# A weight stream stored as two half-chunks, so that its packets are 4096 bytes

### Which function is being tuned?

```
def trunk(x, p, bpool, bsc, bcf, pos0, P):
    h = x
    for i in range(DEPTH):                                   # DEPTH = 2
        f = swiglu(rmsnorm(h, g_f1_pre), w_f1_gate, w_f1_up, w_f1_down)   # 1024 -> 2816 -> 1024
        h = h + 0.5 * rmsnorm(f, g_f1_post)
        mo = mixer(rmsnorm(h, g_mix_pre), ...)               # one projection 1024 -> 6144, three branches
                                                             # (pooling, 3-tap and 31-tap convolution), gates, w_o
        h = h + rmsnorm(mo, g_mix_post)
        f = swiglu(rmsnorm(h, g_f2_pre), w_f2_gate, w_f2_up, w_f2_down)
        h = h + 0.5 * rmsnorm(f, g_f2_post)
        gate = sigmoid(rmsnorm(h, g_ple_pre) @ w_ple_gate)
        h = h + rmsnorm((p[i] @ w_ple_proj) * gate, g_ple_post)
    return rmsnorm(h, g_final), ...
```

### Which lines change?

The host writes each chunk as two halves, one after the other: first the left 1024 columns of all 128 rows, then the right 1024. The transfer reads both halves and puts them side by side, so that the chunk in the buffer is what it was. The number of transfers, their bytes, their order, their waits and all arithmetic stay.

```
@@ the sync engine's loop over chunks
-                sp.dma_start(chunk(c), stream[c]).then_inc(raw_in[SLOTS[c].at], 16)
+                sp.dma_start(chunk(c).rearrange("p (h w) -> p h w", h=2), stream[c].rearrange("h p w -> p h w")).then_inc(raw_in[SLOTS[c].at], 16)
@@ def _stream(i):
-    out = np.empty((NCHUNK, P, CW), np.float32)
+    out = np.empty((NCHUNK, 2, P, CW // 2), np.float32)
     bank_of = {q: _bank(i, j.L, j.ph, j.i) for q, j in enumerate(JOBS)}
     for c, row in enumerate(CHUNKS):
         for n, b in enumerate(row):
-            out[c, :, n * BANK:(n + 1) * BANK] = bank_of[b.q][b.k * P:(b.k + 1) * P]
+            half, first = divmod(n * BANK, CW // 2)
+            out[c, half, :, first:first + BANK] = bank_of[b.q][b.k * P:(b.k + 1) * P]
     return out
```

### Where does the old version spend its time?

The page is one execution under the profiler, slowest core; times in us unless marked ns, Lnnn a source line. Parts: engine busy times, 40 slices in busy tenths (PEclk is TensorE's granted clock), DMA queues, the critical chain, the costliest instruction groups (busy, mean ns, idle before and its releaser), DMA issues.

```text
span 710.1 us, 9535 instructions; the slowest of 8 cores (705.3 to 710.1 us)
## 1 busy us (share of the span) xinstructions
PE 605.8 (85%) x3207; PEld 329.7 (46%) x3207; DVE 210.1 (30%) x380; ACT 198.6 (28%) x288; POOL 73.1 (10%) x104
## 2 busy tenths in 40 slices
PE   2999989899899997766999776698978999787597
PEld 1666656765355643222664332263433563333165
DVE  3788877666611110000121000012511110000012
ACT  3677756364321121100221110022221111110021
POOL 0000000206720000000000000005640000000000
PEclk9999989899999999999999999999899999999999
DMA  8999999999999999999999999999999999999920
GB/s 244 329 336 335 326 332 334 335 335 337 333 315 332 342 341 339 317 336 341 340 335 329 335 333 335 335 335 332 340 337 311 339 338 341 339 318 342 335 99 16
DMA packets 32622, 225.56 MB, mean 318 GB/s; under 512 B 4544, under 2 KB 4672, under 8 KB 5696
## 3 DMA queue, kind: packets, MB, share of 16 engines
q1 hardware_dynamic: 32288, 223.41, 94.5%
q10 hardware_dynamic: 288, 1.54, 0.5%
HBM read 223.14 MB, written 1.80 MB: 317 GB/s over the span
## 4 chain that ended last, share of the span: by engine, by line
SPq 53%; DMA 21%; PE 17%; issue 3%; DVE 3%; POOL 2%; ACT 1%; DVEq 0%; POOLq 0%; ACTq 0%
SPq L323 52%; DMA raw<-in_stream 11%; DMA more<-in_stream 10%; PE ps L371 4%; PE ps L377 2%; PE ps L378 2%; PE ps L379 2%; PE ps L402 2%; PE ps L410 2%; DVE w_lo L644 2%; POOL prod L905 1%; PE ps L392 1%; ACT w_hi L489 1%; DVE cc L794 0%; SPq L315 0%
## 5 line engine op out<-in xcount | busy, mean ns | idle before, releaser
L371 PE MATMUL ps<-raw,xb 128*64 128x512 f32 x576 | 137.4, 609 | 19.7 <-DMA raw<-in_stream 18.7
L507 ACT ACTIVATE z<-ps,rms 128x512 f32<-128x512 f32 (+1 forms) x72 | 49.2, 684 | 237.9 <-PE ps L371 223.8
L644 DVE TENSOR_TENSOR w_lo<-raw,w_hi 128x2048 fp32r<-128x2048 f32 (+2 forms) x72 | 103.7, 1448 | 35.9 <-ACT w_hi L489 35.3
L392 PEld LDWEIGHTS ps<-fold,z 128*128 128x128 f32 x656 | 80.0, 193 | 57.4 <-issue 56.9
L489 ACT ACTIVATE w_hi<-raw 128x2048 fp32r<-128x2048 f32 (+1 forms) x44 | 82.5, 1876 | 51.4 <-DMA raw<-in_stream 38.3
L392 PE MATMUL ps<-fold,z 128*128 128x64 f32 x656 | 90.2, 282 | 0.4
L371 PE MATMUL ps<-more,xb 128*64 128x512 f32 x320 | 75.0, 600 | 12.4 <-DMA more<-in_stream 12.0
L371 PEld LDWEIGHTS ps<-raw,xb 128*64 128x64 f32 x576 | 39.4, 138 | 87.3 <-issue 85.3
L878 POOL TENSOR_TENSOR rms<-var,minus_half 64x1 f32<-64x1 f32 (+2 forms) x20 | 12.9, 644 | 576.3 <-DVE var L715 576.3
L377 PE MATMUL ps<-w_hi,xa 128*94 128x512 f32 x128 | 53.4, 417 | 17.6 <-DVE w_lo L644 17.6
L663 DVE TENSOR_TENSOR gs<-ps,sig 128x128 f32<-128x128 f32 (+1 forms) x44 | 13.5, 307 | 178.8 <-ACT sig L519 177.9
(11 more groups left out here) (107 smaller groups left out, 476.7 us busy)
## 6 DMA issues: line engine op xcount, KB each, us to landing
raw<-in_stream SPq DMA_DIRECT2D x150, 1024.0 KB, 33.2
more<-in_stream SPq DMA_DIRECT2D x60, 1024.0 KB, 34.7
hist<-in_hist SPq DMA_DIRECT2D x2, 752.0 KB, 31.3
out_states<-hist ACTq DMA_DIRECT2D x2, 752.0 KB, 11.8
pw<-in_pool_w SPq DMA_DIRECT2D x2, 256.0 KB, 30.0
h<-in_x SPq DMA_DIRECT2D x1, 376.0 KB, 3.6
pars<-in_par SPq DMA_DIRECT2D x1, 348.5 KB, 5.7
out_y<-fq SPq DMA_DIRECT2D x1, 256.0 KB, 2.9
```

The lines of the kernel that those rows point to most:

```text
L371: mm = pe.matmul(acc(b.q, slice(half, half + MAIN)), s, chunk(c, cols), start=b.k < 2, stop=b.k >= j.kt - 2, skip_group_check=True)
L392: mm = pe.matmul(fm(q)[:, k, :], z[:, q % 2, features], fold[:, :], start=True, stop=True)
L507: act.activation(z[rows, q % 2, :], acc(q, rows), ACT.Copy, scale=scale).then_inc(z_ready, 1)
L644: dve.tensor_tensor(w_lo[:, s % HOLD, cols], chunk(SPLIT[s], cols), w_hi[:, s % HOLD, cols].bitcast(F32), ALU.subtract).then_inc(lo_ready, ...
```

### How long did it take before?

| what | before |
|---|---|
| median of 3 runs | 715.65 us |
| the profiled execution's own time | 711.75 us |
| its span, slowest core | 710.1 us |
| spans of the 8 cores | 705.3 to 710.1 us |
| TensorE busy (matmul) | 605.8 us, 85% |
| VectorE, ScalarE, GpSimd busy | 210.1, 198.6, 73.1 us |
| moved by DMA | 225.56 MB, mean 318 GB/s, 32622 packets |

### What was predicted before the run?

The prediction took the full DMA engines to bound the kernel: time is bytes over rate plus a 35 us arithmetic tail. With the same bytes and no visible fixed packet cost, it expected 716 us, range 702 to 732.

### Did it help?

Run time went up by 1.7%.

The kernel became slower: 726.63 us, median of 4 runs (723.38 to 729.32), against 715.06 us for the kernel before in 4 runs (714.29 to 716.98). The ratio is 1.0173, with a 95% interval of 1.0137 to 1.021; 1.73% of 715.06 us is 12.4 us. The profiled execution's span grew from 710.1 to 721.7 us.

A forecast was written before the change was run, and what follows sets the result against it.

The forecast's parts named there:

- 0.36 for slower: Whole kernel: the chance given to a slower time, beside 0.30 for faster and 0.34 for within 0.3%.
- the case that the forecast called its expectation: Whole kernel: no change that matters, 716 us; chance 0.34 for within 0.3%.
- The stream is full and sets the end, with the last chunk's landing; the arithmetic behind it does not change.: DMA engines full from about 18 us to the last chunk's landing at 674.6 us, then 35 us of unchanged arithmetic.
- If a packet has no fixed cost that shows, two of 4096 bytes take the same 391 ns as one of 8192.: Stream's packets on each engine: 26,880 more packets add no time if no fixed cost shows; 391 ns per 8192 bytes.
- Issuing twice as many packets is no limit.: Issue of the stream's chunks: 0.66 us each, doubled 1.31 us, well under the 3.13 us a chunk takes.
- Five chunks in flight are enough, if the queue holds a fixed number of packets.: DMA queue: about ten chunks in flight would become five, still 16 us of work.
- The dip while two smaller transfers land, 0.5 us, may be a price per packet; a tenth of it for each chunk is 10 us, 726 us.: Rate dip as hist and pw land, 420 to 432 us: if a packet price, 10 us over 210 chunks; slower's chance 0.36.
- Halves lying closer together may be read at the best slices' rate, 342 GB/s.: Stream's reads from memory: 342 GB/s instead of 335, 2% of 657 us, giving 702 us; faster's chance 0.30.

### Why the forecast missed: packets have a price

The forecast was no change that matters, 716 us in a range of 702 to 732 us, with 0.36 for slower. The time was 726.63 us, a ratio of 1.0173 (1.0137 to 1.021). The range held it, but it was wide enough for either sign, and its upper end was not worked out from a row; the case that the forecast called its expectation did not come, and the largest chance, 0.36, stood beside it on slower.

The main cause is a fixed time that each packet takes of its DMA engine. The engines are full from 18 us until the chunk that TensorE waits for last is nearly in, before and after, so this time adds to the stream, and the stream sets the end. Worked out from times, for each engine's share of the added packets: the change added 26,880 packets, 1,680 for each of 16 engines, and cost 12.4 us, 7.4 ns each (5.8 to 8.9 by the interval of the ratio). Two halves lying 256 bytes apart in place of one row, at the same pitch, cost 13.6 us, 8.1 ns each. Packets of 2048 bytes added 5,040 for each engine and cost 40.0 us, 7.9 ns each. Three layouts and three sizes give one price, 7 to 8 ns.

The packets' own records show it directly. The trace holds the time and the size of every packet, and one time is by far the commonest for each size: 309 ns for 8192 bytes, 229 for 6016, 159 for 4096 and 84 for 2048. These four lie on one line, 9 ns plus 37.5 ns for each 1024 bytes. What the mean has beyond the commonest did not grow with the number of packets: for 8192 bytes it is 82 ns in one packet, 82 ns in two and 74 ns in four (means of 391, 200 and 103 ns, between 100 and 650 us on the slowest core).

The steps of the forecast, each in a few words:

- "The stream is full and sets the end, with the last chunk's landing; the arithmetic behind it does not change." Right in what it was used for, misread in one point: the chunk at the end of the chain is the 205th of 210, and five more land behind it while TensorE works. The engines' share is 1.00 in the three long stretches before and after, the rate fell from 333, 335 and 334 GB/s to 325, 327 and 326, and the tail behind that chunk's multiplication is 33.4 us in both traces.
- "If a packet has no fixed cost that shows, two of 4096 bytes take the same 391 ns as one of 8192." This is the step that failed: it put the fixed time of a packet at nothing, and the trace of the kernel before already says otherwise. Its commonest records are 309 ns for 8192 bytes, 229 for 6016 and 84 for 2048, where a time that goes by the bytes alone would be 227 and 77 for the last two. These 9 ns on 1,680 packets for each engine are 15 us, an estimate that needed no run of the change. At 327 GB/s two packets take 401 ns, not 391 (2 x 4096 bytes x 16 engines / 327 GB/s).
- "Issuing twice as many packets is no limit." Right: the engines stayed full, and with each half issued as a transfer of its own, 420 transfers instead of 210, the ratio was 1.0185 (1.0139 to 1.0232), the same loss within the intervals.
- "Five chunks in flight are enough, if the queue holds a fixed number of packets." Fewer in flight cost nothing that matters: with 8192-byte packets, at most seven chunks in flight gave 1.0034 and four gave 0.9967. But the queue does not hold a fixed number of packets (below).
- "The dip while two smaller transfers land, 0.5 us, may be a price per packet; a tenth of it for each chunk is 10 us, 726 us." This was the forecast's strongest way to slower, and it named the right mechanism. That it came within 1 us of the time is luck, as its tenth was a guess: the measured price is 12.4 us over 210 chunks, 0.059 us for 128 packets. The dip of 0.5 us is eight times that, and the rest of it is no larger than the scatter of short stretches: after the change, two stretches of 4 us side by side, filled by the stream but for two packets, run at 306 and 336 GB/s.
- "Halves lying closer together may be read at the best slices' rate, 342 GB/s." Not so. Where the halves lie is without effect: 512 KB apart, 256 bytes apart, or each read as an unbroken 512 KB, the ratio is 1.0173, 1.0213 and 1.0185.

The Trainium skill, page "DMA: Bandwidth & Descriptors", section "Why small descriptors are slow (HBM only)", says that each packet has a fixed overhead of about 3 cycles in the DMA engine and 32 bytes of descriptor to move, and section "Specifications" sets 512 bytes as the least transfer for the full rate. The traces agree that a fixed price per packet exists, 9 ns in the commonest records. They differ on the size from which it can be forgotten: in this stream 4096 bytes lose 2.1% of the rate against 8192 (330 against 337 GB/s at the same pitch), and 2048 bytes lose 5 to 6% (316 and 320 against 337).

What stays open: what an engine does in the 9 ns, moving the packet through or fetching its descriptor, since every packet has its own. All the runs here change the number of reading and of writing pieces together, on all 8 cores, and no run separated them. Open too is why the times give 7 to 8 ns and not 9. In the traced pair the engines were busy 14.6 us longer each, 8.7 ns for each added packet, but the span grew by 11.6 us.

### What carries over to other kernels?

Where the DMA engines are full and the stream sets the end, count the packets: each costs its engine 7 to 9 ns here, so 4096-byte rows instead of 8192 cost 2% and 2048-byte rows 5.6% of this kernel. Make the unbroken run of a row as long as the buffer allows, and don't rearrange rows in memory for their own sake: a gap behind each row gave 0.9996. A price this small is not read from one 4 us stretch; compare means over 100 us and more, or the commonest time of a packet for each size. And a condition ("if a packet has no fixed cost") is no likeliest case until a row bears it out.

### What did the runs show of the hardware?

- The queue holds neither a fixed number of packets nor of bytes. With 8192-byte packets a chunk landed 33.2 us after its issue, with 4096 bytes 23.3 us, with 2048 bytes 17.4 us. Divided by the time of a chunk at each rate (1,048,576 bytes at 334, 327 and 318 GB/s: 3.14, 3.21 and 3.30 us) these are some 10.6, 7.3 and 5.3 chunks, or 1,350, 1,860 and 2,700 packets, all estimates from these times. A count at each issue from 200 us on of the transfers issued and not yet landed, itself included, has medians of 11, 8 and 6. Up to 16 buffers were there, so it was not the buffers that ended at 11.
- Depth is cheap: with 4 MB in flight, landing 12.4 us after issue, the stream ran at 335 to 341 GB/s on every core, and the time was 0.9967 (0.9947 to 0.9986) of that with the queue as deep as it goes.
- The same program does not take the same time everywhere: the kernel before took 715.06 us beside the changed kernel, and 706.24 and 701.50 us on the two chips of the other runs, 2% between the ends, so only ratios on one chip are compared.
